# Weights of 72 columns in place of 8 in the per-sample retention matmuls of a hybrid decoder step

## The diff under test

The blocks of `q_diag` get 72 columns where they had 8. The 64 new ones are zero, so rows 8 to 71 of the group's output in PSUM become zeros, which nothing reads. The diagonal is written with a stride of 73 elements instead of 9. The tile grows from 64 to 576 elements a partition, and what is allocated behind it moves by 2048 bytes.

```diff
+QW = 72
...
-    q_diag = sb("q_diag", [P, DEC, DEC])
+    q_diag = sb("q_diag", [P, DEC, QW])
...
             for b in range(DEC):
-                mm = pe.matmul(ps_s1[0:DEC, 0:P], q_diag[:, b, :], s_new[:, b * P:(b + 1) * P], start=b == 0,
+                mm = pe.matmul(ps_s1[0:QW, 0:P], q_diag[:, b, :], s_new[:, b * P:(b + 1) * P], start=b == 0,
                                stop=b == DEC - 1)
...
-            diagonal = q_diag[:, :, :].rearrange("p a b -> p (a b)")[:, 0:DEC * DEC:DEC + 1]
+            diagonal = q_diag[:, :, :].rearrange("p a b -> p (a b)")[:, 0:DEC * QW:QW + 1]
             v.tensor_tensor(diagonal, qk[:, 0, SEQ:R], rs8[:, 0, :], ALU.mult)
```

## The computation

```python
def _retention_chunk(q, k, v, S, log_g):          # q, k, v: (batch, head, L, 128), S: (batch, head, 128, 128)
    ...
    o_cross = jnp.einsum('bhid,bhdv->bhiv', q, S) * cross_decay[None, :, :, None]
    ...
    S_new = (jnp.exp(log_g * L)[None, :, None, None] * S
             + jnp.einsum('bhjd,bhjv->bhdv', k * k_decay[None, :, :, None], v))
    return o_intra + o_cross, S_new

def _mixer(h, S0, buf0, pos, w_in, w_out, ...):
    z = h @ w_in
    q, k, v, g_r, a, b, g_c = jnp.split(z, SPLITS, axis=-1)
    ...
    m = jnp.concatenate([ret_out, conv_out], axis=-1) @ w_out
```

## Where the time went without the edit

| | |
|---|---|
| median of 3 runs | 1227.89 us (1226.49 to 1230.88) |
| the profiled execution | 1230.08 us, span 1228.1 us |
| TensorE (PE) busy | 1198.4 us, 98% |
| VectorE (DVE) busy | 926.7 us, 75% |
| ScalarE (ACT) busy | 604.2 us, 49% |
| share of PE in the chain that ended last | 86% |
| mean granted TensorE clock | 0.998 |

### Profiler output for the unedited kernel

One profiled execution on the slowest core, in us unless ns is written; L12 is line 12 of the kernel. 1 busy time (PEld: TensorE's weight loads), 2 busy tenths in 40 slices (PEclk: granted clock), 3 DMA queues, 4 the chain that ended last, 5 costly groups with the idle time before them and its releaser, 6 DMA issues.

```text
span 1228.1 us, 25325 instructions
## 1 busy us (share of the span) xinstructions
PE 1198.4 (98%) x9822; PEld 1182.5 (96%) x9822; DVE 926.7 (75%) x1441; ACT 604.2 (49%) x908; POOL 95.0 (8%) x112
## 2 busy tenths in 40 slices
PE   5999999999999999999999999999999999999998
PEld 5999989999999999999999999999999999998998
DVE  6798898889986644487869979989899764446763
ACT  6442555555546444544544435555555564455351
POOL 0000000000000011411120000000000000123000
PEclk9999999999999999999999999999999999999999
DMA  6665655545545644415565564555555446542362
GB/s 261 219 226 182 194 191 192 184 179 193 187 157 189 236 177 174 169 39 202 183 226 195 201 197 180 203 178 188 191 196 198 157 172 223 189 172 103 135 227 86
DMA packets 42017, 225.69 MB, mean 184 GB/s; under 512 B 6112, under 2 KB 12256, under 8 KB 17888
## 3 DMA queue, kind: packets, MB, share of 16 engines
q1 hardware_dynamic: 27936, 199.37, 45.1%
q10 hardware_dynamic: 14016, 25.42, 6.4%
HBM read 210.97 MB, written 13.81 MB: 183 GB/s over the span
## 4 chain that ended last, share of the span: by engine, by line
PE 86%; DVE 7%; DMA 3%; ACT 2%; issue 1%; ACTq 0%; SPq 0%; DVEq 0%
PE accum_all L442 26%; PE accum_all L443 25%; PE accum_all L444 25%; PE ps L508 2%; DVE wlo L990 2%; DMA raw<-w_in 2%; PE accum_all L533 1%; ACT whi L661 1%; PE accum_all L534 1%; PE accum_all L535 1%; PE ps L458 1%; DMA raw<-w_gate 1%; DVE acc L1297 1%; DVE tmp L1066 1%; PE ps L516 0%
## 5 line engine op out<-in xcount | busy, mean ns | idle before, releaser
L442 PE MATMUL accum_all<-a_hi,whi 128*128 128x264 f32 x2080 | 595.3, 286 | 14.1 <-DVE wlo L990 14.1
L443 PE MATMUL accum_all<-a_lo,whi 128*128 128x264 f32 x2080 | 590.2, 284 | 0.0
L444 PE MATMUL accum_all<-a_hi,wlo 128*128 128x264 f32 x2080 | 589.6, 283 | 0.0
L990 DVE TENSOR_TENSOR wlo<-raw,whi 128x2048 fp32r<-128x2048 f32 x186 | 431.6, 2321 | 194.1 <-ACT whi L661 192.2
L661 ACT ACTIVATE whi<-raw 128x2048 fp32r<-128x2048 f32 x182 | 347.6, 1912 | 166.0 <-DMA raw<-w_in 72.2
L442 PEld LDWEIGHTS accum_all<-a_hi,whi 128*128 128x128 f32 x2080 | 392.4, 189 | 18.3 <-issue 17.5
L443 PEld LDWEIGHTS accum_all<-a_lo,whi 128*128 128x128 f32 x2080 | 392.7, 189 | 0.8
L444 PEld LDWEIGHTS accum_all<-a_hi,wlo 128*128 128x128 f32 x2080 | 390.8, 188 | 0.0
L442 PE MATMUL accum_all<-b_hi,whi 128*128 128x264 f32 x672 | 190.8, 284 | 0.0
L443 PE MATMUL accum_all<-b_lo,whi 128*128 128x264 f32 x672 | 190.4, 283 | 0.0
L444 PE MATMUL accum_all<-b_hi,wlo 128*128 128x264 f32 x672 | 190.3, 283 | 0.0
(11 more groups left out here) (194 smaller groups left out, 1211.1 us busy)
## 6 DMA issues: line engine op xcount, KB each, us to landing
raw<-w_in SPq DMA_DIRECT2D x112, 1024.0 KB, 4.8
raw<-w_out SPq DMA_DIRECT2D x32, 1024.0 KB, 4.8
raw<-w_gate SPq DMA_DIRECT2D x32, 1024.0 KB, 4.8
s_new<-s_ret ACTq DMA_DIRECT2D x16, 512.0 KB, 3.5
ss_out<-s_new ACTq DMA_DIRECT2D x16, 512.0 KB, 2.6
raw<-w_pw SPq DMA_DIRECT2D x8, 1024.0 KB, 4.8
x<-x_t SPq DMA_DIRECT2D x4, 528.0 KB, 9.6
y_t<-x SPq DMA_DIRECT2D x4, 528.0 KB, 5.1
```

Of the source, the lines that this page charges most:

```text
L442: pe.matmul(accum[bank][:, 0:R], w_hi[:, w:w + P], hi, start=k == 0, stop=False)
L443: pe.matmul(accum[bank][:, 0:R], w_hi[:, w:w + P], lo, start=False, stop=False)
L444: mm = pe.matmul(accum[bank][:, 0:R], w_lo[:, w:w + P], hi, start=False, stop=k == k_tiles - 1)
L990: v.tensor_tensor(wlo[:, slot, :], raw[:, side, :], whi[:, slot, :].bitcast(F32), ALU.subtract).then_inc(s.lo_ready, 1)
```

## On the chip

About level: a run takes 0.23% less time than it did.

| | before | after |
|---|---|---|
| median of 14 runs each | 1227.72 us | 1226.97 us |
| lowest and highest | 1226.44 to 1231.79 us | 1222.63 to 1228.19 us |
| ratio, 95% interval | | 0.9977 (0.9967 to 0.9987) |
| span of the profiled execution | 1228.1 us | 1225.4 us |
| mean granted clock in it | 0.998 | 0.995 |

The kernel became 0.23% faster, 2.8 us by the ratio (1.6 to 4.1 us by its interval).

What follows compares the result with a forecast made beforehand. TensorE was taken to bound the head stages; 0.26 us saved in each of 14 groups on the path gave 3.6 us, so 1224.3 us was predicted, with a range of 1222.0 to 1229.0 us.

Steps and rivals of the forecast that it cites:

- TensorE bounds the head stages: Head stages, from 184 us: TensorE's matmuls follow each other without a gap on the chain of waits.
- 1.90 us in place of 2.16 for a group and its successor: Eight fp32 sample matmuls plus the next matmul: 1.84 + 0.32 us becomes 1.76 to 1.78 + 0.12, saving 0.26 us a group.
- An array that is set up for narrow weights and must run empty: Around each group: the 0.26 us is the array emptying before and behind narrow weights; 72 columns should count as full width.
- Weights of 32 columns show no pause: 32-column weights take 0.11 us each; if the group's 0.2 us has another cause, nothing gained and 0.112 us pitch costs 0.8 us.
- The pause stays and the wider load isn't hidden: Sample groups: pause stays and 72-column loads add some 0.01 us a pass, giving 1230.5 us; a slower result was given 0.05.
- The memset that grows ends long before the first weights land: Kernel start: the longer memset finishes long before the first weights arrive; no time was charged for it.
- 14 groups count: Of sixteen groups, each layer's first loses its gain where TensorE waits for ScalarE's og; 14 x 0.26 = 3.6 us are left.

## Afterwards

### Why the prediction was right, and how large the gain is

**The main cause.** The kernel before loaded weights of 8 columns for its samples' matmuls between matmuls with 128. Each group of eight such narrow matmuls, sixteen instructions (passes), cost 0.29 us more on TensorE than the same group with 65 or more columns: the first load could not start under the matmul ahead, and behind the group TensorE paused. Call the time from the last matmul ahead of a group to the second matmul behind it the stretch. It is 2.28 us with 8 columns and 1.99 us with 72. With 64 columns it is 2.33 us and with 65 columns 1.99 us, though the loads take nearly the same time, 137 and 138 ns. With the blocks laid out for 72 columns and only the first 8 read, it is 2.28 us, and the kernel runs at 1.0006 (0.9994 to 1.0019) of the time before. With the width alternating between 8 and 72 columns inside a group the weight loads (PEld) paused at each change, 0.16 to 0.22 us, and a pair of changes cost 0.25 us.

The Trainium skill, "TensorEngine Tiling (Array Packing)", section Tiling Modes, says that switching the tiling mode, not merely the tile, drains TensorE, and lists columns of 32, 64 and 128. The runs fit this: the pause is there at 8, 32 and 64 columns and gone at 65 and 72, and it comes at changes only.

**"TensorE bounds the head stages."** Right. From 184 to 330 us TensorE was busy in all 146 us of both traces, and fifteen of the sixteen groups lie whole on the chain of waits before and after. Between the last two groups of each layer the chain leaves TensorE for VectorE for most of 9 us, but this took nothing from the gain, as the sums over the head stages below show.

**"1.90 us in place of 2.16 for a group and its successor."** Right, a little too careful: 1.75 + 0.12 = 1.87 us. The estimate took the pitch of 128-column weights, 0.11 us a pass; with 72 columns the sixteen passes took 1.75 us. So the gain is 0.29 us a group and not 0.26.

**"An array that is set up for narrow weights and must run empty."** The part on the width is shown, by the step between 64 and 65 columns and by the alternating widths: the cost comes when the width crosses that step. That the array is set up anew and runs empty for it is the reading that fits; the traces show only that the next load starts late and that the loads pause behind the group.

**"Weights of 32 columns show no pause", the doubt.** The observation was right and the doubt was not. The two instructions with 32 columns, ahead of a head's scores, are transposes. Written as matmuls they took 0.53 us more from the transpose ahead of them to the second matmul of the scores (1.29 us in place of 0.76), of which 0.22 are the two extra passes. So these narrow transposes cost no pause and narrow matmuls with the same weights do; whether it is the transposing or the single pass that spares it is open. The Trainium skill, "TensorEngine Tiling (Array Packing)", section Restrictions and Gotchas, names transpose mode with fp32 input as something that column tiling excludes, which fits this. The dearer pitch that the doubt added, 0.112 us a pass, did not come with 72 columns either (1.75 / 16 = 0.109 us).

**"The pause stays and the wider load isn't hidden", the way to a slower kernel.** This did not happen with 72 columns, and it is what happened with 64: the pause stayed and the group took 1.89 us in place of 1.84, 0.003 us a pass where 0.01 was feared.

**"The memset that grows ends long before the first weights land."** Right: it took 0.54 us in place of 0.11 and began at 1.30 us, and the first matmul started at 13.81 us.

**"14 groups count."** Nearly. In both layers the first group waits for the new states, so it gains only behind its first start: in layer 2 it took 1.92 us from there to the second matmul behind it (758.86 to 760.78 us) in place of 2.07 (759.85 to 761.92), and this lies on the chain of waits. In layer 1 much the same gain, 0.14 us, is off the chain, since TensorE waits behind the group for the normalised output that ScalarE copies. The other fourteen groups gain all of 0.29 us, 4.1 us.

**The head stages as a whole.** The start of the second matmul behind the eighth group of layer 1, before and after:

```profile
362.01 0.28 PE L443 MATMUL accum_all<-a_lo,whi 128*128 128x264 f32 x1
```

```profile
362.05 0.28 PE L447 MATMUL accum_all<-a_lo,whi 128*128 128x264 f32 x1
```

From the last matmul ahead of the second group (186.54 and 188.68 us) to there it took 175.47 us before and 173.37 us after, at a granted clock of 1.00 in both. In layer 2 it was 175.45 and 173.36 us. So the seven groups of a layer gave 2.10 and 2.09 us, 4.2 us in all, and nothing between them took any of it back.

**Where the rest is: 4.2 us in these traces, 2.8 us by the ratio.** The spans of the two traces differ by 2.7 us only (1228.1 and 1225.4 us), so 1.5 us were lost outside the head stages. The forecast left the granted clock out, and the time of a run goes with it: over the runs of each kernel, a mean clock lower by 0.001 goes with some 1 us more (0.8 to 1.3 us, by straight lines through the runs of each). In single places TensorE is granted half its clock for some microseconds in some executions; in the eight traces this was seen between 25 and 40 us in five, between 520 and 535 us in four, between 1120 and 1135 us in five, and close to the end in seven. The stretch from 30 to 35 us of three traces (busy us and instructions of PE, PEld, DVE, ACT, POOL, then granted clock, DMA share, GB/s), first before, then with 72 columns, then with the blocks laid out for 72 columns and 8 read:

```profile
30.00:35.00 5.00, 5.00 (x44) 5.00 (x44) 2.15 (x2) 1.91 (x1) 1.95 (x1) 1.00 1.04 364
```

```profile
30.00:35.00 5.00, 5.00 (x25) 5.00 (x24) 3.27 (x2) 1.91 (x1) 2.77 (x1) 0.50 1.02 342
```

```profile
30.00:35.00 5.00, 5.00 (x25) 5.00 (x24) 3.22 (x2) 1.91 (x1) 2.55 (x1) 0.50 1.04 344
```

At 0.50, which is 1.2 of 2.4 GHz, 25 matmuls start where 44 do at 1.00; the 19 missing ones are 19 x 0.12 = 2.3 us. TensorE was busy all through in each of them, so what brings the fall isn't seen in these rows. The mean granted clock doesn't hold all of it: at the start of the kernel the matmuls stepped 0.22 us apart until 17.05 us in the trace before and until 18.35 us in the changed one, where the profile lists 1.00 for both. In all, the second group of layer 1 came 2.14 us later in the changed trace.

In the comparison with 65 columns the mean granted clock was 0.9983 over the 16 runs before and 0.9969 over the 11 runs with 65 columns. Among runs at equal clock the gap is mostly larger than the 3.3 us of the ratio: at 0.997 the medians are 1230.8 and 1226.2 us, at 0.998 1228.8 and 1225.7 us, at 0.999 1229.5 and 1222.9 us, so 4.6, 3.1 and 6.6 us, from two to six runs each. They lie on both sides of the 4.2 us and are too few to size it. The 14 runs with 72 columns had a mean clock of 0.9966.

Whether the change itself lowers the clock is open. The runs with the blocks laid out for 72 columns and 8 read had a mean of 0.9967 against 0.9975 for the kernel before beside them, which speaks against the wide weights as the cause; the five runs with alternating widths and the same layout had 0.9984, which speaks against the layout.

**The number.** The forecast was 3.6 us and 1224.3 us; the ratio gives 2.8 us, and the median was 1226.97 us. That 3.6 lies so near to 2.8 is in part luck: the gain of a group was taken 0.03 us too small, and what happens outside the head stages, the clock above all, was left out. These two errors work against each other. The forecast gave a change of less than 0.3% a chance of 0.51, and 0.23% is such a change.

### What to carry to other kernels

When a few small matmuls stand between large ones, look at the starts on the chain of waits and not at durations: a load that begins no sooner than its own matmul, and a load path that idles behind it with nothing to wait for, were here the marks of a change between narrow and wide weights. Padding the weights of such matmuls with zeros to 65 or 72 columns took the pause away here, for 0.29 us a group; with 72 the tile in memory is nine times as large. Padding to 32 or 64 only made the group longer. Gather narrow matmuls in one run if they can't be padded: a pair of changes cost 0.25 us around one matmul, 0.29 us around eight and 0.31 us around the two written in place of transposes. And look at the time over whole stages too: a gain of 4 us in a kernel of 1227 us was plain there and blurred in the total, where the runs of one kernel differ by 5 us.

### What the runs showed of the hardware

- The step lies between 64 and 65 columns of weights, with nothing gained below it: the group took 1.84, 1.86 and 1.89 us with 8, 32 and 64 columns, and 1.75 us with 65 and with 72.
- A narrow fp32 transpose between wide ones costs no pause (0.11 us each with 32 columns); the same weights in matmuls cost 0.12 us ahead and 0.20 us behind.
- One load took 90 ns with 8 columns, 110 with 32, 137 with 64, 138 with 65 and 143 with 72, under matmuls of about 0.11 us a pass. The longer loads were hidden with 65 and 72 columns, and nearly so with 32 and 64, where the group grew by 0.02 and 0.05 us. The Trainium skill, "TensorE: Matmul & The Clock Gate", section LDWEIGHTS, gives columns / 1.2 in ns. The growth agrees, (143 - 90) / 64 = 0.83 ns a column, on top of a constant part of some 83 ns.
- The granted clock fell to half (0.50 from 30 to 35 us) under a TensorE that was busy without a gap, in some executions and not in others.
